# First chunk of the feed-forwards and of the MLP computed token-major, begun on the first token tile

## The diff under test

The first chunk of both feed-forwards (gate and up unit) and the first up unit of the MLP are computed token-major: 128 tokens of `x_hi` or `x_lo` are the stationary operand and the unit's 256 columns the moving one, so that each product concerns one token tile. The products of tile 0 are issued between the transposes of tile 0 and those of tile 1, those on `x_hi` ahead of those on `x_lo`; most of the dummy products go. The gate rows lie in `bank[0]`, the up rows in `bank[6]`, the MLP rows in `bank[4]`. The hidden chunk then comes out token-major, and TensorE turns it (`pe_turn_hidden`, four transposes) in the middle of the next chunk's first unit. In feed-forward 1 (`early`) the products with the gate's `w_lo` come ahead of the rest of the up unit, in feed-forward 0 behind it. VectorE subtracts the second quarter of tile 0 ahead of the rows of tile 1 in the layer norms, and takes `w_lo` of the second gate unit (`v_split(eng, u0 + 2)`) after the first chunk's SiLU product instead of before the gate's sum; the MLP likewise. ScalarE rounds unit 1 between the two tiles in feed-forward 0.

```diff
@@ -610,7 +611,7 @@
-            return 4 * ev + 2 * i + h + 1, bank[4 + 2 * h + i]
+            return 4 * ev + 2 * i + h + 1, bank[5 if (ev, h) == (5, 0) else 4 + 2 * h + i]
@@ -647,16 +648,72 @@
-        def pe_ffn(eng, f, rounds):
+        def in_rows(b, w, src, i, ks, begin=False):
+            for k in ks:
+                last = mm(b[:, i * CH:(i + 1) * CH], src[:, k, i * P:(i + 1) * P], w[:, k, :],
+                          start=(begin and k == 0), stop=False)
+            return last
+        FIRST, SECOND, ALL = range(4), range(4, KT), range(KT)
+        def tile_rows(eng, b, w, ev, rounds, i):
+            for h, ks in ((0, FIRST), (1, SECOND)):
+                eng.wait_ge(x_rounded, 4 * ev + 2 * i + h + 1)
+                in_rows(b, w, x_hi, i, ks, i == 0 and h == 0)
+            for h, ks in ((0, FIRST), (1, SECOND)):
+                eng.wait_ge(x_ready, 4 * rounds + 2 * i + h + 1)
+                in_rows(b, w, x_lo, i, ks)
+        def first_gate_up(eng, unit, ev, rounds, idle, early):
+            (ahi, alo), (bhi, blo) = ([part(w, (unit + j) % SLOTS, KT) for w in (w_hi, w_lo)] for j in range(2))
+            pe_norm(eng, ev, x, ((0, 0), (0, 1)))
+            keep_warm(bank[5], idle)
+            eng.wait_ge(hi_done, 2 * unit + 2)
+            tile_rows(eng, bank[0], ahi, ev, rounds, 0)
+            if early:
+                eng.wait_ge(lo_done, unit + 1)
+                in_rows(bank[0], alo, x_hi, 0, ALL)
+            eng.wait_ge(hi_done, 2 * unit + 4)
+            in_rows(bank[6], bhi, x_hi, 0, ALL, True)
+            pe_norm(eng, ev, x, ((1, 0), (1, 1)))
+            in_rows(bank[6], bhi, x_lo, 0, ALL)
+            tile_rows(eng, bank[0], ahi, ev, rounds, 1)
+            if early:
+                in_rows(bank[0], alo, x_hi, 1, ALL).then_inc(unit_done, 1)
+            in_rows(bank[6], bhi, x_hi, 1, ALL)
+            in_rows(bank[6], bhi, x_lo, 1, ALL)
+            if not early:
+                eng.wait_ge(lo_done, unit + 1)
+                in_rows(bank[0], alo, x_hi, 0, ALL)
+                in_rows(bank[0], alo, x_hi, 1, ALL).then_inc(unit_done, 1)
+            eng.wait_ge(lo_done, unit + 2)
+            in_rows(bank[6], blo, x_hi, 0, ALL)
+            in_rows(bank[6], blo, x_hi, 1, ALL).then_inc(unit_done, 1)
+        def pe_turn_hidden(eng, ready, count, b):
+            eng.wait_ge(ready, count)
+            for i in range(NT):
+                for k in range(2):
+                    last = nc.tensor.transpose(b[:, k * SEQ + i * P:k * SEQ + (i + 1) * P],
+                                               ffn_h[:, i * CH + k * P:i * CH + (k + 1) * P], ident[:, :])
+            last.then_inc(h_turned, 1)
+        def pe_ffn(eng, f, ev, rounds, idle):
             u0 = U_FFN[f]
...
-            def gate_up(i, unit, final=False):
+            def gate_up(i, unit, final=False, between=None):
                 eng.wait_ge(lo_done, unit + 1)
                 eng.wait_ge(gate_read, i + f * NCH)
-                project_apart(slots[0], pair45).then_inc(unit_done, 1)
+                project_apart(slots[0], pair45, False, between).then_inc(unit_done, 1)
                 eng.wait_ge(lo_done, unit + 2)
                 eng.wait_ge(up_read, i + f * NCH)
+                if between:
+                    eng.wait_ge(h_ready, f * NCH + 1)
                 if final:
@@ -667,11 +724,8 @@
-            first_apart(eng, u0, rounds, pair45).then_inc(unit_done, 1)
-            eng.wait_ge(hi_done, 2 * u0 + 4)
-            project_apart((u0 + 1) % SLOTS, pair67, False,
-                          lambda: eng.wait_ge(lo_done, u0 + 2)).then_inc(unit_done, 1)
-            gate_up(1, u0 + 2)
+            first_gate_up(eng, u0, ev, rounds, idle, f == 1)
+            gate_up(1, u0 + 2, between=lambda: pe_turn_hidden(eng, product_done, f * NCH + 1, bank[6]))
             eng.wait_ge(seeded, 8 + 8 * f)
@@ -689,7 +743,8 @@
                 if fresh:
-                    project_apart(slot, pair67).then_inc(unit_done, 1)
+                    project_apart(slot, pair67, False,
+                                  lambda: pe_turn_hidden(eng, sq_done, 1, bank[4])).then_inc(unit_done, 1)
                     return
@@ -702,7 +757,23 @@
-            first_apart(eng, U_MLP, 6, pair45).then_inc(unit_done, 1)
+            hi, lo = (part(w, U_MLP % SLOTS, KT) for w in (w_hi, w_lo))
+            pe_norm(eng, 5, nbuf, ((0, 0), (0, 1)))
+            keep_warm(bank[4], 2)
+            eng.wait_ge(hi_done, 2 * U_MLP + 2)
+            for h, ks in ((0, FIRST), (1, SECOND)):
+                eng.wait_ge(x_rounded, 4 * 5 + h + 1)
+                in_rows(bank[4], hi, x_hi, 0, ks, h == 0)
+            eng.wait_ge(x_ready, 4 * 6 + 1)
+            in_rows(bank[4], hi, x_lo, 0, FIRST)
+            pe_norm(eng, 5, nbuf, ((1, 0), (1, 1)))
+            eng.wait_ge(lo_done, U_MLP + 1)
+            in_rows(bank[4], lo, x_hi, 0, ALL)
+            eng.wait_ge(x_ready, 4 * 6 + 2)
+            in_rows(bank[4], hi, x_lo, 0, SECOND)
+            eng.wait_ge(x_ready, 4 * 6 + 3)
+            tile_rows(eng, bank[4], hi, 5, 6, 1)
+            in_rows(bank[4], lo, x_hi, 1, ALL).then_inc(unit_done, 1)
             for j in range(3):
@@ -1003,14 +1073,12 @@
                       lambda: pe_pair(eng, 3))
-            pe_norm_end(eng, 3, x, 13, 3)
-            pe_ffn(eng, 1, 3)
+            pe_ffn(eng, 1, 3, 3, 2)
             pe_first_values(eng)
...
             row_phase(eng, U_WO2, 5, 0)
-            pe_norm_end(eng, 5, nbuf, 7, 6)
             pe_mlp(eng)
@@ -1085,7 +1153,14 @@
                     eng.wait_ge(n_ready, n + 2 * i + h + 1)
+                    if i == 0:
+                        eng.wait_ge(gate_read, n // 12 * NCH + 1)
                     nc.scalar.activation(acc[i][h], x[:, i, half(h)], ACT.Copy, scale=factor).then_inc(seeded, 1)
+        def s_first_round(eng, n, b, rounded):
+            eng.wait_ge(h_turned, n)
+            nc.scalar.activation(h_hi[0], b[:, :].rearrange("p (a b) -> p a b", a=2), ACT.Copy).then_inc(rounded, 1)
@@ -1096,6 +1171,10 @@
+            def first_tanh():
+                eng.wait_ge(unit_done, u0 + 1)
+                nc.scalar.activation(ffn_e, bank[0][:, :], ACT.Tanh, scale=0.5).then_inc(tanh_done, 1)
@@ -1104,10 +1183,10 @@
             s_split(eng, u0 + 2)
-            tanh_of(0)
+            first_tanh()
             s_split(eng, u0 + 3)
             s_seed(eng, 12 * f, ALPHA)
-            round_h(0, None)
+            s_first_round(eng, f + 1, bank[6], h_rounded)
             with eng.Fori(1, NCH - 1) as i:
@@ -1131,7 +1210,9 @@
             s_split(eng, U_MLP + 2)
-            round_h(0, None)
+            eng.wait_ge(unit_done, U_MLP + 1)
+            nc.scalar.activation(ffn_e, bank[4][:, :], ACT.Relu).then_inc(relu_done, 1)
+            s_first_round(eng, 3, bank[4], m_rounded)
             with eng.Fori(0, (NCH2 - 1) // 3 - 1) as i:
@@ -1469,16 +1551,20 @@
             v_low(eng, ev, 0, 0)
+            if ev == V_NORM:
+                v_rows(eng, link, 1, n, n_ready)
+                v_low(eng, ev, 1, 0)
+                v_split(eng, unit)
+                v_low(eng, ev, 0, 1)
+                v_low(eng, ev, 1, 1)
+                return
+            v_low(eng, ev, 0, 1)
             v_rows(eng, link, 1, n, n_ready)
             v_low(eng, ev, 1, 0)
-            if ev == V_NORM:
-                v_split(eng, unit)
-            v_low(eng, ev, 0, 1)
             v_low(eng, ev, 1, 1)
...
                 v_split(eng, 0)
-            if ev != V_NORM:
-                v_split(eng, unit)
+            v_split(eng, unit)
@@ -1539,12 +1625,19 @@
+            two = lambda v: v.rearrange("p (a b) -> p a b", a=2)
+            eng.wait_ge(tanh_done, f * NCH + 1)
+            V.scalar_tensor_tensor(ffn_t, ffn_e, 1.0, bank[0][:, :], ALU.add, ALU.mult).then_inc(gate_read, 1)
             v_split(eng, u0 + 2)
-            gate_total(0, u0)
+            eng.wait_ge(gate_read, f * NCH + 1)
+            eng.sem_inc(silu_done, 1)
+            eng.wait_ge(unit_done, u0 + 2)
+            V.scalar_tensor_tensor(ffn_h, ffn_t, 0.5, bank[6][:, :], ALU.mult, ALU.mult).then_inc(product_done, 1)
+            eng.wait_ge(product_done, f * NCH + 1)
+            eng.sem_inc(up_read, 1)
             v_split(eng, u0 + 3)
-            silu(0)
-            hidden(0, u0 + 1)
-            low(0)
+            eng.wait_ge(h_rounded, f * NCH + 1)
+            V.tensor_tensor(h_lo[0], two(bank[6][:, :]), h_hi[0].bitcast(F32), ALU.subtract).then_inc(h_ready, 1)
             with eng.Fori(1, NCH - 1) as i:
@@ -1583,9 +1676,14 @@
+            two = lambda v: v.rearrange("p (a b) -> p a b", a=2)
+            eng.wait_ge(relu_done, 1)
+            V.scalar_tensor_tensor(ffn_h, bank[4][:, :], 0.0, ffn_e, ALU.max, ALU.mult).then_inc(sq_done, 1)
             v_split(eng, U_MLP + 2)
-            square(0, U_MLP, True)
-            low(0)
+            eng.wait_ge(m_rounded, 1)
```

(14 more changed lines are left out.)

## The computation

```python
def _swiglu(x, w_gate, w_up, w_down):
    return (jax.nn.silu(x @ w_gate) * (x @ w_up)) @ w_down

x = _layernorm(ALPHA * x + h, ln_mix_g[i], ln_mix_b[i])                       # layers i = 0, 1
x = _layernorm(ALPHA * x + _swiglu(x, w_gate[i], w_up[i], w_down[i]), ln_ffn_g[i], ln_ffn_b[i])
...
def squared_relu_mlp(xn, w_up, w_down):
    return jnp.square(jax.nn.relu(xn @ w_up)) @ w_down

x = x + token_mixer(rms_norm(x, norm_mix_g), ...)                             # third block
x = x + squared_relu_mlp(rms_norm(x, norm_mlp_g), w_up, w_down)
```

## Where the time went without the edit

| | |
|---|---|
| median of three executions | 973.32 us (972.93 to 973.4) |
| the profiled execution | 972.43 us, its span 970.6 us |
| TensorE (PE) busy | 958.1 us, 99% |
| VectorE (DVE) / ScalarE (ACT) busy | 674.3 us / 468.4 us |
| chain that ended last | PE 96%, of it the line of all products (L501) 94% |
| granted TensorE clock | 9 tenths or more in all 40 slices |
| `w_lo` subtraction, half a unit, DVE | 1220 ns mean |
| `w_hi` rounding, half a unit, ACT | 1049 ns mean |
| `x_lo` subtraction, one quarter (128 tokens, 512 features), DVE | 686 ns median |
| `x_hi` rounding, one quarter, ACT, first normalization | two in 1.20 us |
| tanh of a gate chunk, ACT / its SiLU product, DVE | 633 ns mean / 0.69 us |
| `w_up` unit after the first chunk of feed-forward 0 | issued at 32.87 us, ACT begins to round it at 39.83 us, behind 0.65 us of idle time that ended on this load |

### Its profile

One profiled execution on the slowest core, in us unless ns is written; L12 is line 12 of the kernel. 1 busy time (PEld: TensorE's weight loads), 2 busy tenths in 40 slices (PEclk: granted clock), 3 DMA queues, 4 the chain that ended last, 5 costly groups with the idle time before them and its releaser, 6 DMA issues.

```text
span 970.6 us, 15378 instructions
## 1 busy us (share of the span) xinstructions
PE 958.1 (99%) x5903; PEld 845.7 (87%) x5903; DVE 674.3 (69%) x968; ACT 468.4 (48%) x721; POOL 34.6 (4%) x63
## 2 busy tenths in 40 slices
PE   9999999999999999999999999999999999999997
PEld 7888888888898888888888889899999888888886
DVE  3886766676787876767678487876876676666663
ACT  3543434435666353443445556566654453443432
POOL 2100002000000000000001000000000000000000
PEclk9999999999999999999999999999999999999999
DMA  8766666639533566665653845444565546565541
GB/s 294 239 214 201 199 231 207 215 130 260 145 129 107 169 217 212 196 215 174 211 178 106 255 131 131 137 135 163 175 192 192 180 134 213 180 207 178 201 144 43
DMA packets 142160, 175.67 MB, mean 181 GB/s; under 512 B 7152, under 2 KB 121009, under 8 KB 142110
## 3 DMA queue, kind: packets, MB, share of 16 engines
q1 hardware_dynamic: 138896, 166.55, 53.5%
q0 software_dynamic: 2656, 8.31, 2.7%
q10 hardware_dynamic: 558, 0.12, 0.1%
HBM read 173.88 MB, written 1.09 MB: 180 GB/s over the span
## 4 chain that ended last, share of the span: by engine, by line
PE 96%; DVE 2%; ACT 1%; issue 1%; POOL 0%; DVEq 0%; POOLq 0%
PE bank L501 94%; PE bank L744 1%; DVE x_both L1434 1%; PE bank L621 1%; DVE stats L1447 0%; DVE x_rows L1462 0%; DVE x_rows L1455 0%; ACT x_both L1074 0%; ACT arena L1195 0%; ACT arena L1323 0%; PE bank L633 0%; ACT arena L1299 0%; DVE mv L1449 0%; DVE vareps L1424 0%; DVE x_rows L1917 0%
## 5 line engine op out<-in xcount | busy, mean ns | idle before, releaser
L501 PE MATMUL bank<-x_both,w_hi 128*128 128x256 f32 (+1 forms) x2112 | 436.2, 330 | 0.5 <-DVE x_both L1434 0.5
L1047 DVE TENSOR_TENSOR w_lo<-raw,w_hi 128x1024 fp32r<-128x1024 f32 x308 | 362.4, 1220 | 96.1 <-ACT w_hi L1035 95.8
L501 PEld LDWEIGHTS bank<-x_both,w_hi 128*128 128x128 f32 x2112 | 356.1, 190 | 41.3 <-issue 6.5
L1035 ACT ACTIVATE w_hi<-raw 128x1024 fp32r<-128x1024 f32 x308 | 307.9, 1049 | 99.7 <-PE bank L501 98.9
L501 PE MATMUL bank<-x_both,w_lo 128*128 128x256 f32 (+1 forms) x1512 | 285.3, 283 | 0.0
L501 PEld LDWEIGHTS bank<-x_both,w_lo 128*128 128x128 f32 (+1 forms) x1512 | 229.2, 191 | 3.0
L501 PE MATMUL bank<-w_hi,arena_r 128*128 128x512 f32 x672 | 190.9, 393 | 0.2 <-DVE arena_r L1583 0.2
L501 PEld LDWEIGHTS bank<-w_hi,arena_r 128*128 128x128 f32 x672 | 124.9, 188 | 26.5 <-issue 0.8
L501 PE MATMUL bank<-w_lo,arena_r 128*128 128x512 f32 x336 | 106.6, 391 | 0.0
L1506 DVE TENSOR_REDUCE arena<-bank 128x512 f32<-128x1024 f32 x57 | 69.6, 1221 | 48.3 <-PE bank L501 48.3
L501 PEld LDWEIGHTS bank<-w_lo,arena_r 128*128 128x128 f32 x336 | 63.1, 188 | 13.7
(11 more groups left out here) (168 smaller groups left out, 597.6 us busy)
## 6 DMA issues: line engine op xcount, KB each, us to landing
raw<-w_up SPq DMA_DIRECT2D x76, 512.0 KB, 4.5
raw<-w_down SPq DMA_DIRECT2D x76, 512.0 KB, 4.2
raw<-w_in SPq DMA_DIRECT2D x60, 512.0 KB, 4.6
raw<-w_gate SPq DMA_DIRECT2D x44, 512.0 KB, 4.7
raw<-w_qkv SPq DMA_DIRECT2D x24, 512.0 KB, 4.6
raw<-w_o SPq DMA_DIRECT2D x16, 512.0 KB, 4.0
table<-bias_vectors POOLq DMA_DIRECT2D x12, 256.0 KB, 4.2
raw<-w_pa SPq DMA_DIRECT2D x4, 512.0 KB, 4.3
```

The source lines that it names most:

```text
L501: return nc.tensor.matmul(*a, skip_group_check=True, **k)
L1035: nc.scalar.activation(w_hi[slot][:, c], raw[slot][:, c], ACT.Copy).then_inc(hi_done, 1)
L1047: last = nc.vector.tensor_tensor(w_lo[slot][:, c], raw[slot][:, c], w_hi[slot][:, c].bitcast(F32), ALU.subtract)
```

## On the chip

Run time stayed within half a per cent, down by 0.4%.

The changed kernel takes 969.43 us (median of 8 executions, 968.52 to 971.56), the kernel before 973.26 us (8 executions, 972.43 to 975.51). The ratio is 0.996, 95% interval 0.995 to 0.9971: faster by 0.4%, some 3.8 us. The forecast was 967.6 us with 965.8 to 970.2; the measured time lies in the slower part of that range, and the gain is two thirds of the forecast one. One of the eight executions, the slowest (971.56 us), has a mean granted clock of 0.996, the others 0.998 or 0.999.

The account below looks back on a forecast made before the run. TensorE was taken to bound the kernel (busy 99% of the span). Gains of 3.4 (feed-forward 1), 0.5 (feed-forward 0) and about 2.0 us (MLP) sum to 5.9; later waits may take some back: 967.6 us, range 965.8 to 970.2.

Parts of the forecast that it names:

- A gain at a first chunk stays to the end: At the three first chunks: TensorE bounds the kernel, busy 99% of the span, so time gained there should last.
- The work costs the same in rows: First-chunk products: 12 groups of eight, same columns streamed, about 0.94 us a group; only the dummy-filled time before them goes.
- Feed-forward 1: Its first chunk: four of twelve groups come early, gaining 3.9 us less 0.5 for four transposes: 3.4 us.
- The MLP: Its first up unit: one and a half of six groups come early, 2.5 us less 0.3 to 0.5: about 2.0.
- the step that failed: Feed-forward 0, first chunk: three groups come early, gain 1.0 us despite a TensorE stall, less 0.5 for transposes: 0.5.
- the forecast wait: Feed-forward 0: TensorE stalls 1.9 us for the second gate unit's subtraction, behind its tanh and SiLU product, ready at 39.7.
- later waits: After the first chunks: waits for weights may take back some gain, as units are released up to 2 us later.
- The way to a slower kernel: TensorE's clock falls in gaps dummies filled; one first chunk costs 11.2 us more, ending near 978.6 us; slower 0.03.

## Afterwards

### Why the prediction was right, and where it was wrong

**The main cause.** The kernel got 3.8 us faster (969.43 against 973.26) because TensorE, which was 99% busy and set the end, now does first-chunk products where it ran dummies between the transposes of the two token tiles. Feed-forward 1 became 3.13 us and the MLP 1.92 us shorter from the first tile's rounding to the first down product. With the token-major layout kept but the products of tile 0 issued only after the second turn, in these two places, the kernel took 973.56 us and was no longer faster than the kernel before (ratio 1.0007, 0.9996 to 1.0019).

**A gain at a first chunk stays to the end: right.** All between and behind the three stretches takes 875.33 us before and 875.43 us after. The loads that are released later took nothing back there.

**The work costs the same in rows: nearly.** The forecast had 0.94 us for eight products; 40 in a row took 4.87 us (29.79 to 34.66), 0.97 us for eight. The four transposes of the hidden chunk were put at 0.5 us and cost 0.48: the first half of the second gate unit and its turn take 4.13 us (40.43 to 44.56), the half alone took 3.65 before (40.72 to 44.37). The Trainium skill (TensorE: Matmul & The Clock Gate, section Back-to-back issue gap) puts the gap of isolated warm products of N columns at N / 2.4 + 2.5 ns, which makes an estimate of 109 ns for 256 columns, and says that in a stream of weight loads and products both set the spacing. Here each product has its own weight load, the distance is 122 ns (4.87 us for 40), and the measurement decides.

**Feed-forward 1: right, 3.4 us forecast, 3.13 measured.** The forecast had four of the twelve groups of eight products early, the transposes of tile 1 moved by 0.7 us, and the rest (`w_lo`) of the second gate unit ready just in time. The four groups came early, and the rest was ready 0.06 us ahead of its use (342.54, 342.60). The transposes start 1.16 us later and not 0.7 (4.64 us after the rounding of tile 0, before 3.48), since TensorE is busy with the four groups until then (330.16 to 334.06). The products behind them start 5.43 us after that rounding, where the forecast has 5.3, and the eight groups take 7.75 us (334.85 to 342.60) instead of 7.5. Its 3.9 us ahead of the transposes' cost is 4.0 by its own numbers (344.37 less 340.4).

**The MLP: right, 2.0 us forecast, 1.92 measured.** Its second up unit starts 2.36 us earlier, counted from the rounding of tile 0. With the products of tile 0 held back behind the second transposes 0.92 us of this stayed and 1.44 went; the 0.92 goes with products that start on the rounded part alone, which no run changes by itself.

**Feed-forward 0: the step that failed.** The forecast was a gain of 0.5 us. It counted the new wait for the second gate unit's rest (1.9 us, measured 1.76) and a start of that unit 1.0 us earlier (from the first transposes 17.23 us after, 18.27 before: 1.04), and took the 0.5 us left after the transposes as a gain. It did not follow the hidden chunk. Its transposes put it into a bank that the second up unit will write, so that TensorE now has to wait until the chunk has been rounded and subtracted, and on ScalarE this rounding stands behind a 1 MB load, the rounding of the loaded unit and 2.14 us of seeds (the scaled rows that it writes into the accumulators). TensorE waited another 1.38 us there.

With the hidden chunk rounded ahead of the seeds, the path from ScalarE's start on the loaded unit to the second up unit fell from 5.44 to 4.20 us and the wait to 0.62 us, and the kernel took 967.79 us; with 1.5 MB of norm vectors loaded later the wait was gone, and the kernel took 967.24 us. Neither of the two is clear of the change's 969.43 us by the intervals of the ratios. Taking out the forecast wait alone brought the second up unit only 0.19 us closer to the first transposes (24.69 us, 24.88 with the change), since TensorE came earlier to the next wait, which grew to 2.71 us; that kernel took 969.9 us, partly by a fallen clock. With both the vectors and that rest moved the kernel took 966.62 us, which is clear of it and shows what this stage could give.

Not even the sign of this stage can be read from one pair of traces. In the first pair 1.10 us were lost in it (29.41 us before, 30.51 after). But the changed feed-forward 0 took 29.77 us in a second trace (of the kernel with the early start left out in the other two places), and with its old first chunk put back and a load as late the stretch took 30.42 us; that kernel took 0.9959 of the time before, against 0.996 with the change. So the stage gained nothing that these runs can tell, where 0.5 us was forecast.

**The sum: 5.9 us forecast (967.6 us, with 0.2 us kept back for later waits), 3.8 measured.** The gain of feed-forward 1 and the MLP carries the result. Feed-forward 0 and the small misses above make it smaller than forecast.

**What stays open.** The two stages gained 5.05 us in the traces, the kernel some 3.8, interval 2.8 to 4.9 us. Feed-forward 0 (1.10 us) and a start that was 0.75 us longer, in dummy products that the change does not touch, explain the traces' difference of 3.1 us; how the medians share the rest is below what these executions resolve. It is open too why the 1 MB load lands early in one trace and late in another.

**The way to a slower kernel** that the forecast named, a fallen clock, did not occur in the profiled execution of the changed kernel (1.00 in the windows from 36 to 62 us, in spite of 3.1 us of new waits). Its slowest execution (971.56 us) has a mean granted clock of 0.996, against 0.998 or 0.999 in the other seven; it was not profiled, so where its clock was lower is not known. The clock did fall in feed-forward 0 of the kernel with the second gate unit's rest moved alone: from the first product of the second up unit to the first down product it took 8.40 us, the changed kernel 5.63, so the fall cost 2.8 us, not the 11.2 of the forecast.

### What to carry to other kernels

Where TensorE runs dummies while a normalization finishes its second tile, orient the first products so that each needs one tile only, and begin on the part that is ready first; this paid 1.9 and 3.1 us in two places, nothing that could be told in the third, and cost up to half a microsecond of transposes a place. Beginning on the part that is ready first was not tested by itself. Then follow the new operand to its last reader: a bank or buffer that is now shared puts a wait on the engine that sets the end, and it stands behind everything that the side engines have queued ahead of it. A wait that another one hides is worth nothing until the later one is gone, so take out the last wait of a chain first.

### What the hardware showed that had not been expected

- The same load (the second up unit of feed-forward 0, 1 MB) took 6.96 us from its issue to its use in the trace of the kernel before, and 8.20 to 9.43 us in the five others in which GpSimd's loads of norm vectors (1.5 MB) are issued some 4 us ahead of it; with the vectors loaded later it took 6.59 and 6.51 us in two traces. So the vectors are a likely cause, but the 6.96 us with them in place shows that they do not explain the late landing alone. The Trainium skill (DMA: Bandwidth & Descriptors, section Queues, rings and completion order) says that a DMA engine takes turns between the queue rows it has work for, packet by packet. That loads of two queues then slow each other would fit these landing times; no run here shows the turns themselves.
- TensorE's clock fell to 0.50 (1.2 GHz) after a stretch in which it had been busy for 1.30 of 4 us, with one wait of 2.71 us, and stayed there for some 6 us; in the changed kernel two waits of 1.76 and 1.38 us, with all products of the second gate unit between them, left it at 1.00. The Trainium skill (TensorE: Matmul & The Clock Gate, part 1) ties the granted clock to how busy the engine has lately been; the windows agree.
